# Output projection ahead of the norm's transposes, row stores on SyncE, weight copies ahead of the result row

**Profiler page.** One profiled execution on the slowest core, in us unless ns is written; L12 is line 12 of the kernel. 1 busy time (PEld: TensorE's weight loads), 2 busy tenths in 40 slices (PEclk: granted clock), 3 DMA queues, 4 the chain that ended last, 5 costly groups with the idle time before them and its releaser, 6 DMA issues.

```text
span 1689.6 us, 21550 instructions
## 1 busy us (share of the span) xinstructions
PE 1496.7 (89%) x6957; PEld 586.1 (35%) x6958; DVE 652.0 (39%) x1326; ACT 482.0 (29%) x663; POOL 202.2 (12%) x158
## 2 busy tenths in 40 slices
PE   4999999886999879999789878789998999998894
PEld 2576455543323223333223222223332333332231
DVE  1356655475333233333223322233433433332333
ACT  4022233321323233233222222223322332232333
POOL 1000000001111011121002100112211111110111
PEclk8999986995999999999999999999999999999997
DMA  9443440534999999789999999998599996299703
GB/s 369 179 142 134 150 150 0 158 134 171 405 376 384 404 404 347 277 290 398 405 404 368 398 404 404 397 367 296 168 405 382 373 361 222 50 391 404 284 12 118
DMA packets 140504, 485.27 MB, mean 287 GB/s; under 512 B 11608, under 2 KB 14720, under 8 KB 139200
## 3 DMA queue, kind: packets, MB, share of 16 engines
q1 hardware_dynamic: 123792, 443.59, 67.6%
q0 software_dynamic: 11440, 25.73, 6.5%
q10 hardware_dynamic: 5248, 15.64, 2.6%
HBM read 465.77 MB, written 19.15 MB: 287 GB/s over the span
## 4 chain that ended last, share of the span: by engine, by line
PE 40%; SPq 29%; DMA 9%; DVE 6%; issue 4%; ACT 1%; ACTq 1%; DVEq 1%; POOLq 0%
PE bank L1521 19%; SPq L476 16%; SPq L473 12%; PE bank L1532 10%; DMA halls<-in_expert_w_down_dram 6%; DMA halls<-in_expert_w_gate_up_dram 3%; PE bank L1433 2%; PE bank L1323 2%; DVE halls L401 2%; PE bank L1352 1%; PE bank L1409 1%; PE bank L1539 1%; PE bank L1376 1%; PE bank L1508 1%; DVE ada_acc L919 1%
## 5 line engine op out<-in xcount | busy, mean ns | idle before, releaser
L1521 PE MATMUL bank<-halls,xT 128*64 128x512 f32 x3072 | 725.8, 614 | 87.4 <-ACT halls L401 59.2
L1521 PEld LDWEIGHTS bank<-halls,xT 128*64 128x64 f32 x3072 | 213.0, 140 | 528.8 <-issue 339.1
L1532 PE MATMUL bank<-halls,aT 128*64 128x512 f32 x1536 | 354.1, 597 | 11.5 <-DMA halls<-in_expert_w_down_dram 11.4
L401 ACT COPY halls<-halls 128x2048 f32 x144 | 267.2, 1897 | 209.6 <-DMA halls<-in_expert_w_gate_up_dram 181.1
L401 DVE COPY halls<-halls 128x2048 f32 x144 | 170.9, 1223 | 173.9 <-DMA halls<-in_expert_w_gate_up_dram 173.9
L575 POOL DMA_INDIRECT acc_rows<-y_row,row_now x48 | 107.9, 2248 | 1058.2 <-DVE y_row L1220 1038.5
L1205 DVE TENSOR_SCALAR lin<-bank 128x256 f32<-128x256 f32 x96 | 40.7, 424 | 371.3 <-ACT sig L796 357.4
L1532 PEld LDWEIGHTS bank<-halls,aT 128*64 128x64 f32 x1536 | 103.1, 136 | 214.5 <-issue 171.8
L801 ACT COPY aT<-bank 128x256 f32<-128x256 f32 x96 | 35.7, 372 | 370.7 <-PE bank L1539 370.7
L796 ACT ACTIVATE sig<-bank 128x256 f32<-128x256 f32 x96 | 36.7, 382 | 312.2 <-PE bank L1521 297.4
L583 POOL DMA_INDIRECT x_rows<-h_rows,ids x49 | 74.2, 1514 | 26.5 <-issue 23.2
(11 more groups left out here) (266 smaller groups left out, 1013.4 us busy)
## 6 DMA issues: line engine op xcount, KB each, us to landing
halls<-in_expert_w_gate_up_dram SPq DMA_DIRECT2D x256, 1024.0 KB, 18.7
halls<-in_expert_w_down_dram SPq DMA_DIRECT2D x128, 1024.0 KB, 18.6
ring<-in_ada_w_dram SPq DMA_DIRECT2D x12, 2048.0 KB, 15.8
ring<-in_w_in_dram SPq DMA_DIRECT2D x3, 2048.0 KB, 8.0
ring<-in_w_out_dram SPq DMA_DIRECT2D x2, 2048.0 KB, 15.2
ring<-in_w_in_dram SPq DMA_DIRECT2D x3, 1024.0 KB, 16.4
x_in<-in_x_dram ACTq DMA_DIRECT2D x1, 2048.0 KB, 19.6
mod<-mod_row_dram ACTq DMA_DIRECT2D x1, 2048.0 KB, 7.1
```

Source lines behind the costliest of these rows:

```text
L401: copy(halls[:, home:home + UNIT], halls[:, bass.ds(src, UNIT)]).then_inc(unit_copied[u], 1)
L1521: mm = t.matmul(bank[b][PT * c:PT * c + PT, :], xT[:, k % 4, k // 4, :], home_of(UPC * b + q)[:, kk, c * CW:(c + 1) * CW], start=False, st ...
L1532: mm = t.matmul(bank[2][PT * hf:PT * hf + PT, :], aT[:, b, m, c, :], home_of(2 * UPC + q)[:, kk, hf * CW:(hf + 1) * CW], start=(k == 0), s ...
```

**Old kernel.**

| what | before |
|---|---|
| median of the runs | 1684.72 us |
| the profiled execution: its time, its span | 1691.55 us, 1689.6 us |
| mean granted clock of TensorE | 0.947 |
| busy: TensorE, VectorE, ScalarE, GpSimd | 1496.7, 652.0, 482.0, 202.2 us |
| bytes moved, mean rate | 485.27 MB, 287 GB/s |

**Computes.**

```python
x = x + gate1 * hybrid_mixer(h, w_in, ...)          # ends in o @ w_out, 1024 x 1024
h = modulate(rmsnorm(x, norm2_gain), shift2, scale2)
logits = h @ router_w + router_b                    # 32 experts
top_val, top_idx = top_k(logits, 4); gates = softmax(top_val)
...
def expert_block(tok, g, e):
    gu = xt[tok] @ w_gu[e] + b_gu[e]                # 1024 -> 2048
    act = clamped_swiglu(gu)
    return (act @ w_dn[e] + b_dn[e]) * g            # 1024 -> 1024
x = x + gate2 * (sum of a token's four experts)
return rmsnorm(x, final_gain)
```

**Modification.** TensorE's last projection group goes ahead of the first tile's transposes and router product, and ScalarE's and VectorE's orders follow: VectorE's chain by tile is cut into three functions whose calls interleave the tiles, and the work on the expert biases moves behind the tiles' norms. The five stores into `acc_rows` move from ScalarE's queue to SyncE's. TensorE enters the loop after six of the eight gated bias adds. In the loop VectorE copies its three weight units before the result row instead of after it, and ScalarE reads its three table values at the pass's start instead of just before its copies.

```diff
--- before.py
+++ after.py
@@ -453,6 +453,11 @@
                         sp.wait_ge(EXPERT_FREE[u // 2][0], EXPERT_FREE[u // 2][1])
                 sp.dma_start(home_of(u), expert_unit(0, u)).then_inc(unit_loaded[u], 16)
             sp.wait_ge(tables_ready, 1)
+            for n in range(NT):
+                sp.wait_ge(resid_ready, NT + n + 1)
+                if n == 0:
+                    sp.dma_start(acc_dram[SEQ:SEQ + PT, :], resid[0:PT, 0]).then_inc(acc_set, 16)
+                sp.dma_start(acc_dram[n * P:(n + 1) * P, :], resid[:, n]).then_inc(acc_set, 16)
             sp.wait_ge(acc_set, 16 * (NT + 1))
             sp.wait_ge(bgu_ready, 1)
             sp.wait_ge(h2_stored, 16 * NT)
@@ -765,14 +770,14 @@
                 sc.wait_ge(var_ready, 2 + n)
                 a.activation(rstd[:, n:n + 1], ssq[:, 4 + n:5 + n], ACT.Sqrt).then_inc(std_ready, 1)
 
-            for half in range(2):
-                mixed(2, half)
+            mixed(2, 0)
             square_sum(0)
+            mixed(2, 1)
             square_sum(1)
+            mixed(3, 0)
+            square_sum(2)
+            mixed(3, 1)
             h2_out(0)
-            square_sum(2)
-            for half in range(2):
-                mixed(3, half)
             h2_out(1)
             square_sum(3)
             h2_out(2)
@@ -803,25 +808,20 @@
             sc.wait_ge(h2_stored, 16 * NT)
             tokens_in(1)
             sc.wait_ge(tables_ready, 1)
-            for n in range(NT):
-                sc.wait_ge(resid_ready, NT + n + 1)
-                if n == 0:
-                    sc.dma_start(acc_dram[SEQ:SEQ + PT, :], resid[0:PT, 0]).then_inc(acc_set, 16)
-                sc.dma_start(acc_dram[n * P:(n + 1) * P, :], resid[:, n]).then_inc(acc_set, 16)
-            n_passes = sc.value_load(passes_i[0:1, 0:1], min_val=NE, max_val=MAX_PASSES)
             for u in range(STAGED):
                 sc.wait_ge(unit_loaded[u], 16)
                 sc.sem_inc(unit_copied[u], 1)
+            n_passes = sc.value_load(passes_i[0:1, 0:1], min_val=NE, max_val=MAX_PASSES)
             with sc.Fori(0, n_passes) as p:
                 p1, p2 = sc.snap(p + 1), sc.snap(p + 2)
+                e_next = sc.value_load(etab_i[0:1, bass.ds(p1, 1)], min_val=0, max_val=NE - 1)
+                fresh = sc.value_load(fresh_i[0:1, bass.ds(p1, 1)], min_val=0, max_val=1)
+                loaded = sc.snap(e_next * 16 + 16)
                 for b in range(2):
                     sc.wait_ge(unit_used[UPC * b + UPC - 1], p1)
                     sigmoids(b, p1)
                     act_in(b, p1)
                 tokens_in(p2)
-                e_next = sc.value_load(etab_i[0:1, bass.ds(p1, 1)], min_val=0, max_val=NE - 1)
-                fresh = sc.value_load(fresh_i[0:1, bass.ds(p1, 1)], min_val=0, max_val=1)
-                loaded = sc.snap(e_next * 16 + 16)
                 for u in (0, 2, 4):
                     copy_unit(sc, a.copy, u, fresh, loaded, p1)
 
@@ -1071,25 +1071,45 @@
             gate1, shift2, scale2, gate2 = (mod2[:, i * D:(i + 1) * D] for i in range(4))
             link(v.scalar_tensor_tensor(scale2, scale2, 1.0, gain2[:], ALU.add, ALU.mult))
             ve.wait_ge(x_again, 16)
-            for n in range(NT):
+
+            def add_mix(n):
+
                 ve.wait_ge(mix_read, 2 * n + 2)
                 link(v.tensor_tensor(o[:, n], o[:, n], gate1, ALU.mult))
                 v.tensor_tensor(resid[:, n], resid[:, n], o[:, n], ALU.add).then_inc(x2_ready, 1)
+
+            def variance(n):
+
                 ve.wait_ge(ssq_ready, NT + n + 1)
                 v.tensor_scalar(ssq[:, 4 + n:5 + n], ssq[:, n:n + 1], 1.0 / D, EPS, ALU.mult, ALU.add).then_inc(var_ready, 1)
+
+            def norm_rows(n):
+
                 ve.wait_ge(std_ready, 2 + n)
                 link(v.reciprocal(rstd[:, n:n + 1], rstd[:, n:n + 1]))
                 link(v.scalar_tensor_tensor(h2_row[:, n], resid[:, n], rstd[:, n:n + 1], scale2, ALU.mult, ALU.mult))
                 v.tensor_tensor(h2_row[:, n], h2_row[:, n], shift2, ALU.add).then_inc(h2_ready, 1)
-                if n == 1:
-                    ve.wait_ge(bgu_got, 64)
-                    odd = bias_in[:].rearrange("p (f two) -> p f two", two=2)[:, :, 1]
-                    v.tensor_scalar(odd, odd, 1.0, None, ALU.add).then_inc(bias_step, 1)
-                    ve.wait_ge(bias_step, 1)
-                    v.tensor_copy(bias_parts[:], bias_in[:]).then_inc(bias_step, 1)
-                if n == 2:
-                    ve.wait_ge(bias_step, 2)
-                    v.tensor_tensor(bias_in[2 * NE:P, :], bias_in[2 * NE:P, :], bias_parts[2 * NE:P, :], ALU.subtract).then_inc(bias_step, 1)
+
+            add_mix(0)
+            add_mix(1)
+            variance(0)
+            norm_rows(0)
+            variance(1)
+            add_mix(2)
+            norm_rows(1)
+            variance(2)
+            norm_rows(2)
+            add_mix(3)
+            ve.wait_ge(bgu_got, 64)
+            odd = bias_in[:].rearrange("p (f two) -> p f two", two=2)[:, :, 1]
+            v.tensor_scalar(odd, odd, 1.0, None, ALU.add).then_inc(bias_step, 1)
+            variance(3)
+            norm_rows(3)
+            ve.wait_ge(bias_step, 1)
+            v.tensor_copy(bias_parts[:], bias_in[:]).then_inc(bias_step, 1)
+            ve.wait_ge(bias_step, 2)
+            v.tensor_tensor(bias_in[2 * NE:P, :], bias_in[2 * NE:P, :], bias_parts[2 * NE:P, :], ALU.subtract).then_inc(bias_step, 1)
+
             def make_pick(dest_col):
 
                 v.tensor_tensor(pick[:], pass_slots[:].unsqueeze(1).broadcast_to([P, NT, P]),
@@ -1212,14 +1232,14 @@
                 gate_and_multiply(1)
                 v.tensor_scalar(pick_e[:], expert_of_row[:], etab[:, bass.ds(p1, 1)], None, ALU.is_equal).then_inc(pick_e_ready, 1)
                 token_ids(p3, bass.ds(p2, 1))
+                for u in (1, 3, 5):
+                    copy_unit(ve, v.tensor_copy, u, fresh, loaded, p1)
                 ve.wait_ge(unit_used[UNITS - 1], p1)
                 stored = ve.snap(p * 16 + 32)
                 ve.wait_ge(y_stored, stored)
                 ve.wait_ge(rows_known, p1)
                 v.tensor_copy(row_now[:, 0:1], row_of[:, bass.ds(p, 1)])
                 v.scalar_tensor_tensor(y_row[:], bank[2][:], weight_of[:, bass.ds(p, 1)], gate2_row[:], ALU.mult, ALU.mult).then_inc(y_ready, 1)
-                for u in (1, 3, 5):
-                    copy_unit(ve, v.tensor_copy, u, fresh, loaded, p1)
 
             ve.wait_ge(fin_got, 16)
 
@@ -1478,10 +1498,8 @@
             transpose_heads(3)
             mix(2, 1)
             mix(3, 0)
-            h2_transposed(0)
-            router(0)
             mix(3, 1)
-            for n in range(1, NT):
+            for n in range(NT):
                 h2_transposed(n)
                 router(n)
             pe.wait_ge(mask_ready, 1)
@@ -1568,7 +1586,7 @@
             pe.wait_ge(pick_ready, 2)
             token_numbers(e_second)
 
-            pe.wait_ge(resid_ready, 2 * NT)
+            pe.wait_ge(resid_ready, 6)
             pe.wait_ge(bgu_ready, 1)
             with pe.Fori(0, n_passes) as p:
                 p1, p3 = pe.snap(p + 1), pe.snap(p + 3)
```

**Forecast.** Bound ahead of the expert loop by one dependent chain over all engines, in it by TensorE or the weight DMA; 9 us gained ahead, 12 gained in the loop, 12 given back: 9 us, so 1675 us, range 1660 to 1688.

**Effect.**

| what | before | after |
|---|---|---|
| median, runs taken with the result | 1688.80 us (1679.93 to 1694.71, 4 runs) | 1667.76 us (1663.90 to 1669.62, 4 runs) |
| median, timed again beside each other | 1682.79 us (1678.78 to 1693.92, 11 runs) | 1668.39 us (1659.47 to 1677.02, 6 runs) |
| span of the profiled execution | 1689.6 us | 1667.8 us |
| mean granted clock of TensorE in it | 0.947 | 0.96 |

A forecast was written before the change was run, and what follows sets the result against it.

The forecast's parts named there:

- within 1%: Whole kernel: the outcome of a time within 1% of before, chance 0.56; faster by over 1% had 0.33, slower 0.11.
- 9 us ahead of the loop: Ahead of the expert loop: earlier logits, first expert matmul and weight loads together gain about 9 us.
- The logits (the router's result) 3 us earlier: Ahead of the loop: projection groups back to back and overlapped norms bring the logits, at 386.88, about 3 us earlier.
- some 8 us of bias work on VectorE: Ahead of the loop: about 8 us of VectorE bias work behind the last norm becomes the limit for the logits.
- The weight loads of the loop 6 us earlier: At loop entry: SyncE's first weight loads, at 416.07, come about 6 us earlier beyond the logits' 3 us.
- the wait of 2.87 us: At loop entry: the first expert matmul, at 412.92, loses this wait because ScalarE no longer issues the row stores.
- A wait of 0.44 us removed in each of 27 passes, 12 us: In TensorE-bound passes: the 0.44 us wait for VectorE's copy at the second weight unit goes, about 27 times, 12 us.
- 12 us given back where loads stop being the limit: In the loop: late token fetches cost 1.5 us at each of eight turns from loads to TensorE, 12 us.
- the slower kernel that I had feared: In the loop: late fetch delays copies and loads, 1.5 us in some 20 load-bound passes, 30 us; slower 0.11.

**Why the prediction held within its range, and which of its terms failed.**

**The outcome and its main cause.** The changed kernel takes 0.9895 of the time before (0.985 to 0.994 in the runs timed side by side). The main cause is VectorE's order in the expert loop. It copied its share of the next weights only after the result row, so TensorE stopped for 0.44 us at the second weight unit of each pass that it bounds; with the copies first, a pass bound by TensorE takes 22.60 us instead of 23.27. That part alone, in the kernel before, gave a ratio of 0.9937 (0.9902 to 0.9972), 9.9 us from the loop's first loads to the end. TensorE's total wait for VectorE's copies in the loop fell with it from 24.5 us to 0.3. The new order ahead of the loop (the front) alone gave 0.999 (0.9957 to 1.0024) and the moved stores alone 0.9983 (0.995 to 1.0017).

The forecast was 1675 us with a range of 1660 to 1688, a gain of 9 us, with "within 1%" the likeliest; both medians after (1667.76 and 1668.39 us) lie in the range, below its middle. The ratios, 0.989 and 0.9895, lie just outside "within 1%". The sum was 9 us ahead of the loop, 12 gained in it and 12 given back. The traces, counted from the last attention copy (the last copy of attention probabilities, the last thing that both programs do in the same order), show 3.6 us ahead of the loop, 12.7 gained, 2.4 given back and 0.9 lost in the first passes, 13.0 in all. The first term was 5 us too high and the last some 9 us too high; these misses work against each other, so that the sum came near is in part luck. Term by term:

- **The logits (the router's result) 3 us earlier: near in size, its reason met in one trace of the two.** Counted from the last attention copy they came 3.4 us earlier than in the trace of before, and 2.0 earlier than in that of a kernel with only the loop part changed, whose front is the front of before. I held that some 8 us of bias work on VectorE would decide it. In the profile after, VectorE ended that work at 371.99 us and waited 2.73 us for TensorE's router product: TensorE is the limit there, with the granted clock at half during the router, where a tile's product takes 3.62 us instead of 1.97. In a trace of the front alone the clock fell later; there TensorE was done at 367.38 us, VectorE's bias work at 368.94, and the logits started at 368.97, 6.9 us earlier than before from the copy. So the limit that I had named is the one where the clock holds, and the clock was missing from the forecast.
- **The weight loads of the loop 6 us earlier through SyncE's stores of the residual rows: wrong, this step failed.** I took the stores' earlier issue for an earlier landing. The loads wait for the rows to land (6.1 us of recorded wait); with the stores alone moved to SyncE they came 0.06 us earlier. TensorE did start its first expert matmul 4.4 us earlier, and more than the wait of 2.87 us was gone, as forecast; but the passes that follow are bound by those loads, and the end did not move (1360.21 us after the copy, 1360.16 before). The front as a whole brought the loads 3.6 us forward, not 9. The Trainium skill says in "DMA: Bandwidth & Descriptors", section "Issuing engines are not separate DMA queues", that transfers from all issuing engines run on the same 16 DMA engines and that another issuer saves only the time to initiate them. The trace with the stores alone moved agrees: ScalarE was relieved of 4.39 us of issue, and the landing came no earlier.
- **A wait of 0.44 us removed in each of 27 passes, 12 us: right in sum, off in both factors.** The profile before has 21 passes of 23.27 us; eight more of 23.8 to 23.9 stayed as long, all but one. The profile after has 20 passes of 22.60 us, and each saved 0.67. The 0.44 us was the recorded wait alone; the interrupted run of 32 matmuls took 7.70 us and the uninterrupted one 7.04. A quarter of 7.04 is 1.76 us, but the 8 matmuls before the wait took 1.89; three quarters are 5.28, but the 24 behind it took 5.37. These 0.13 and 0.09 us, with the wait, are the saving. Putting ScalarE's table reads back left the pass at 22.60 us, so none of it is theirs. 19 of these passes lie between the fourth token copy and the last: 19 x 0.67 = 12.7 us.
- **12 us given back where loads stop being the limit: wrong, the largest miss.** I had the fetched tokens of the next pass land 1 us after TensorE needs them. The result row did move behind the last copy (595.75 us, after the copy at 594.54), and TensorE does wait longer for VectorE's product of the gate, 33.2 us instead of 13.4. But the fetch, issued at 599.26, lands 7.6 us later by the median, near 606.9, and TensorE, itself held up, uses the rows at 608.16; no wait for them is recorded. The later product is hidden in passes whose end the weight DMA sets: two such passes in a row take 33.4 + 31.7 = 65.1 us now and took 2 x 32.55 = 65.1 before. This speaks against the slower kernel that I had feared too, in which each such pass loses 1.5 us. Between ScalarE's copies of the transposed tokens for the fourth pass and for the last one lie 1167.88 us, where there were 1178.16, a gain of 10.3 us, so 12.7 - 10.3 = 2.4 us were given back, not 12. A sum of that size stands at one turn from TensorE to loads: four passes there took 23.27 + 31.57 + 32.55 + 32.65 = 120.0 us before and 24.81 + 32.57 + 33.43 + 31.72 = 122.5 after. Whether the late fetch, the later product or the loads hold TensorE there was not tried.

**The part of the difference that is not the change's.** Between the two profiled executions lie 21.8 us, and 8.8 of them had arisen before any changed instruction ran: between 240 and 300 us, in the attention stage, the granted clock was 0.64 in one and 0.86 in the other. In the kernel before and in the one with only the stores moved it was 0.64, in the six other traces 0.86 to 0.89. The times fall into two groups some 10 us apart. The two traces at 0.64 are of executions in the later group (1691.55 and 1691.19 us), and over the 36 executions of the kernel before with a mean clock on record the 13 of the later group have 0.947 to 0.953, the others 0.951 to 0.962. Of all executions 15 of 40 before and 2 of 10 of the changed kernel are in the later group. Within the earlier group the medians are 1681.7 and 1666.3 us, within the later 1692.6 and 1676.7: 15 to 16 us in both, where the first medians had differed by 21.0. Leaving this stage out, the two traces of the changed kernel are 13.0 and 13.2 us shorter than that of before, which the interval of the ratio (10 to 25 us of 1683) holds. The Trainium skill's page "TensorE: Matmul & The Clock Gate", section "Part 1: The HAM clock gate (the "warmup" mystery)", states two clock levels, 1.2 and 2.4 GHz, and says that the number of matmuls that the same kernel runs at the lower one before the clock rises differs from run to run. The traces show both levels, and a difference from run to run as well: from 240 to 250 us the granted clock was 0.50 in the kernel before (the lower level) and 1.00 in the changed one (the upper), and the same code of the router met the fall in the second tile's product in the changed kernel and ahead of the fourth's in the front alone.

**What stays open.** Whether the change also shifts how often the attention stage meets the slow pattern: two of ten runs against 15 of 40 before are too few to tell. What lets the clock fall in that stage was not tried either. The parts that the new order and the interleaved norms have in the front's gain are not resolved by single traces. One kernel with ScalarE's reads put back ended 3.4 us earlier than the changed one; it ran once.

**What to carry to other kernels.**

Where an engine both frees a buffer for the next round and finishes the current one, look which of the two the bottleneck engine needs first; putting that first is worth more than its recorded wait shows, here 0.67 us for 0.44. What this reordering delayed cost little, because it was delayed in rounds that a transfer bounds; so compare the landing time with the use before charging it. Moving the stores to another issuer freed the issuer, and did nothing for the loads that waited for the landing. And where two executions can differ ahead of the change, lay their traces on each other from a common instruction, and take enough runs to see both groups.

**What the runs showed of the hardware.**

TensorE's clock was at half with the engine almost always busy: in the attention stage of the kernel before, from 240 to 280 us, the granted clock was 0.50, the lower of its two levels, while TensorE was recorded busy for 39.2 of 40 us, on short matmuls. What decides it was not tried. Up to the end of that stage one execution was 8.8 us behind another of the same instructions. The fetched rows took the same time to land (median 7.6 us, 7.5 before), though in the passes bound by loads their issue had moved by half a pass, from 25.2 us ahead of TensorE's next use of fetched rows (596.64 and 621.82) to 8.9. The five stores of residual rows landed no earlier for being issued 1.3 us earlier from another engine: their median from issue to landing was 6.6 us instead of 5.8.
